# Banded attention pairs: the fourth step's turned weights split ahead of the next exponentials and of the weight piece, the first pair's gate product and projection rows moved

**Profile.** How to read it: one execution, slowest core, us unless ns; L and a number is a source line. 1 busy time by engine, 2 the same in 40 slices (tenths; PEclk the granted TensorE clock), 3 DMA queues, 4 the chain that set the end, 5 groups by cost and what they waited for, 6 DMA issues and landing times.

```text
span 2788.0 us, 38299 instructions
## 1 busy us (share of the span) xinstructions
PE 2709.5 (97%) x14052; PEld 2265.0 (81%) x14052; DVE 1629.9 (58%) x2483; ACT 1136.5 (41%) x1774; POOL 238.2 (9%) x312
## 2 busy tenths in 40 slices
PE   8999999999999999999998999999999998999997
PEld 7888888888888888888877888888788887877776
DVE  5656466666566454442477544435567777467775
ACT  5323155554232242221355423223455555345553
POOL 0000000000000120000021000000212112021111
PEclk9999999999999999999999999999999999999999
DMA  5444421123444433333311233323111111111112
GB/s 177 132 138 138 146 76 53 45 68 102 136 128 133 150 113 103 93 98 98 95 39 39 82 99 96 97 95 90 54 57 49 45 56 34 53 50 39 54 39 68
DMA packets 332459, 240.78 MB, mean 86 GB/s; under 512 B 9424, under 2 KB 310608, under 8 KB 332240
## 3 DMA queue, kind: packets, MB, share of 16 engines
q1 hardware_dynamic: 321168, 205.50, 24.8%
q0 software_dynamic: 11200, 34.09, 4.3%
HBM read 231.96 MB, written 2.10 MB: 84 GB/s over the span
## 4 chain that ended last, share of the span: by engine, by line
PE 87%; DVE 6%; ACT 4%; issue 2%; DMA 0%; POOL 0%; ACTq 0%; DVEq 0%; SPq 0%; POOLq 0%
PE ps L463 25%; PE ps L465 25%; PE ps L464 25%; PE ps L777 2%; PE ps L1316 2%; PE ps L1147 2%; ACT apr L2046 1%; PE ps L1120 1%; PE ps L892 1%; DVE wl L458 1%; PE ps L896 1%; DVE bw_pt_l L2758 1%; ACT sw_pr L1788 1%; DVE tmp L512 1%; DVE x L2324 1%
## 5 line engine op out<-in xcount | busy, mean ns | idle before, releaser
L463 PE MATMUL ps<-act_h,wl 128*128 128x512 f32 x2224 | 888.0, 399 | 11.4 <-DVE act_l L2269 8.9
L465 PE MATMUL ps<-act_h,wh 128*128 128x512 f32 x2224 | 868.7, 391 | 0.0
L464 PE MATMUL ps<-act_l,wh 128*128 128x512 f32 x2224 | 868.1, 390 | 0.0
L458 DVE TENSOR_TENSOR wl<-raw,wh 128x1024 fp32r<-128x1024 f32 x382 | 468.9, 1242 | 336.5 <-ACT wh L454 333.7
L454 ACT ACTIVATE wh<-raw 128x1024 fp32r<-128x1024 f32 x382 | 393.9, 1052 | 458.0 <-PE ps L465 355.0
L463 PEld LDWEIGHTS ps<-act_h,wl 128*128 128x128 f32 x2224 | 419.0, 188 | 101.8 <-DVE wl L458 9.4
L465 PEld LDWEIGHTS ps<-act_h,wh 128*128 128x128 f32 x2224 | 418.5, 188 | 89.0
L464 PEld LDWEIGHTS ps<-act_l,wh 128*128 128x128 f32 x2224 | 419.2, 188 | 86.3 <-issue 4.3
L463 PE MATMUL ps<-h_h,wl 128*128 (+1 forms) x704 | 273.9, 389 | 0.0
L464 PE MATMUL ps<-h_l,wh 128*128 (+1 forms) x704 | 273.9, 389 | 0.0
L465 PE MATMUL ps<-h_h,wh 128*128 (+1 forms) x704 | 273.9, 389 | 0.0
(11 more groups left out here) (331 smaller groups left out, 3836.2 us busy)
## 6 DMA issues: line engine op xcount, KB each, us to landing
raw<-in_ffn_w_gate_up SPq DMA_DIRECT2D x176, 512.0 KB, 4.0
raw<-in_ffn_w_down SPq DMA_DIRECT2D x88, 512.0 KB, 3.8
raw<-in_a_w_in SPq DMA_DIRECT2D x32, 512.0 KB, 4.2
wmod<-in_w_mod POOLq DMA_DIRECT2D x48, 256.0 KB, 3.3
xc<-in_w_mod POOLq DMA_DIRECT2D x48, 256.0 KB, 3.4
raw<-in_sb_w_in SPq DMA_DIRECT2D x24, 512.0 KB, 3.8
raw<-in_b_w_in SPq DMA_DIRECT2D x20, 512.0 KB, 3.8
raw<-in_w_o SPq DMA_DIRECT2D x16, 512.0 KB, 3.8
```

The lines of the kernel that those rows point to most:

```text
L458: dve.tensor_tensor(wl[:, slot, :], raw[:, slot % RAWS, :], f32(wh[:, slot, :]), ALU.subtract).then_inc(lo_done[slot], 1)
L463: pe.matmul(bank, w_lo, r_hi, start=start, stop=False, skip_group_check=skip)
L464: pe.matmul(bank, w_hi, r_lo, start=False, stop=False, skip_group_check=skip)
L465: return pe.matmul(bank, w_hi, r_hi, start=False, stop=stop, skip_group_check=skip)
```

**Timings so far.**

| | us |
|---|---|
| median of 3 runs (lowest, highest) | 2789.05 (2787.81, 2789.89) |
| the profiled execution | 2790.41 |
| its span | 2788.0 |
| PE busy in the span | 2709.5 (97%) |
| DVE busy | 1629.9 (58%) |
| ACT busy | 1136.5 (41%) |
| POOL busy | 238.2 (9%) |

**Computes.**

```python
def block(args):
    s_band = jnp.einsum('bqhgd,bjhd->bhgqj', qb, kb).astype(f32) * ATTN_SCALE
    s_band = jnp.where(mask, s_band, NEG_INF)
    s_ctx = jnp.einsum('bqhgd,bjhd->bhgqj', qb, kc).astype(f32) * ATTN_SCALE
    p = sink_softmax(jnp.concatenate([s_ctx, s_band], axis=-1)).astype(vb.dtype)
    return (jnp.einsum('bhgqj,bjhd->bqhgd', p[..., :n_ctx], vc)
            + jnp.einsum('bhgqj,bjhd->bqhgd', p[..., n_ctx:], vb))
...
out_x = ox.swapaxes(0, 1).reshape(B, S, B_WIDTH) * jax.nn.silu(gx)
```

**Change tried.** Three things move, and nothing is added or removed:

- In step 3 of every pair, `p_hi(c, 3, 0)` on ACT goes ahead of the next exponential, and `p_lo(c, 3, 0)` on DVE goes ahead of `split_lo` of the gate piece. The same is done in step 0 of pair 0.
- In pair 0 the last four parts of the gate projection on PE, which stood ahead of `turned(0, 0, 0)`, are parted: two ahead of it, two behind it.
- In pair 0 the tanh on ACT and the gate product on DVE go from step 2 to step 1.

```diff
                     else:
-                        gate(c, range(4, 8))
+                        gate(c, range(4, 6))
                     turned(c, 0, 0)
                     if c:
                         values(c - 1, 1, 1)
+                    else:
+                        gate(c, range(6, 8))
...
+                        ahead = j == 3 or c == j == 0
+                        if j == (2 if c else 1):
+                            gate(c)
                         if j == 2:
-                            gate(c)
                             if c < 7:
                                 q_hi(c + 1)
...
+                        if ahead:
+                            p_hi(c, j, 0)
                         if nxt:
                             exponential(*nxt, 0)
-                        p_hi(c, j, 0)
+                        if not ahead:
+                            p_hi(c, j, 0)
...
-                        if j == 2:
+                        if j == 2 and c:
                             gate(c)
                         if nxt:
                             bound(*nxt)
+                        if j == 3 or c == j == 0:
+                            p_lo(c, j, 0)
                         if j == 0 and c < 7:
                             split_lo(dve, *(loop_half(st, 2 * (c % 2), (c + 2) // 2) if c < 6 else loop_half(st, 3, 3)))
                         if j == 1 and c < 7:
                             sine(c + 3, 0)
+                        if j == 1 and c == 0:
+                            gate(c)
...
-                        p_lo(c, j, 0)
+                        if j in (1, 2) or c and j == 0:
+                            p_lo(c, j, 0)
```

**Predicted.** PE, busy 97% of the span, was taken as the bound. −2.1 − 1.1 − 2.2 − 0.45 + 6.0 + 1.0 + 1.2 = +2.35 us, plus 2 for the clock, together +4.4: median 2793.5 us, range 2784.5 to 2802.

**Effect.** New time over old: 1.0042, so close to no change.

| | before | changed |
|---|---|---|
| median of 6 runs, us (lowest, highest) | 2789.47 (2787.81, 2790.28) | 2802.12 (2797.43, 2803.28) |
| span of the profiled execution, us | 2788.0 | 2801.1 |
| ratio to before (95% interval) | | 1.0042 (1.0032 to 1.0052) |

The changed kernel is slower by 0.42%, 12 us by the ratio. That is the first rival's result (2795.5 to 2803), not the 2793.5 of the likeliest case, and it lies at the upper end of the stated range, 2784.5 to 2802: the median is 0.1 us above it, the ratio on the 2789.05 of before gives 2800.8.

A forecast was written before the change was run, and what follows sets the result against it.

The forecast's parts named there:

- the first rival: Late loads make PE wait and the clock falls two to four times: 2795.5 to 2803 us; 31 in 100.
- the likeliest case: Late loads make PE idle in step 0, with one new clock fall: 2793.5 us; 40 in 100.
- Pair 0, steps 0 to 2: Pair 0 on PE: moved projection matmuls and the earlier gate product let `turned(0, 3, 0)` start 2.1 us early.
- Step 3: Each pair's step 3: `turned(c, 3, 1)` 2.25 us after `turned(c, 3, 0)`; 1.1 us gained in pair 0, 0.44 in pairs 1 to 5.
- The loads: SP issues both loads 3.35 us after T, the start of `turned(c, 3, 0)`, instead of 1.80.
- From `turned(0, 3, 1)` to `turned(1, 0, 1)`: Pair 0 into pair 1: 10.3 us instead of 10.75, the clock's recovery mostly spent on waiting; −0.45 us.
- D: Time from issue of a pair's loads to landing: taken as 6.0 us, with 5.3 and 6.6 as ends.
- The idle of step 0 in pairs 2 to 5: PE idles 2.0 us before `turned(c, 0, 1)`: +6.0 us for pairs 2, 4 and 5, +1.0 for pair 3.
- from landing to `turned` I take 3.2: From the query piece's landing to `turned(c + 1, 0, 1)`: 3.2 us, with a `split_lo` of 1.22.
- Pair 6: Pair 6 waits for the first piece of its two, which lands sooner: +1.2 us, ends 0 and 2.
- The clock: One clock fall counted for pair 1's new idle place of 2.7 us: +2 us.
- The rival's rule: From the Trainium skill: a kernel's clock went down again after every wait for a DMA, the cost paid in each tile.

The follow-up runs named there:

- the first dose: Kernel before, SyncE only waiting ahead of gate piece n until `p_lo(n - 2, 3, 0)` is through: 2791.54 us, ratio 1.0011.
- pair 0's part alone: Kernel before with only the change to steps 0 to 2 of pair 0, step 3 as before on both engines: 2787.85 us, ratio 0.9995.
- step 3's part alone: Kernel before with only the change to step 3 of all pairs, on ScalarE and VectorE: 2803.7 us, ratio 1.0056.
- the new loads under the kernel before: Kernel before with only SyncE's loads reordered, query piece n + 1 ahead of gate piece n: 2787.91 us, ratio 0.9996.
- SyncE's new order under the changed kernel: Changed kernel with query piece n + 1 loaded ahead of gate piece n from n = 1 on: 2780.58 us, ratio 0.9971.

**Why the prediction was right in its mechanism and short in its size.**

**Pair 0, steps 0 to 2: right.** `turned(0, 3, 0)` was predicted 2.1 us early; it starts at 2517.19 instead of 2518.97, 1.8 us, or 1.9 once the 0.1 us is counted by which this run entered the stage later. The 1.08 us for the gate product are gone. The 1.04 us before `turned(0, 1, 1)` were said to stay and became 1.59. That is the size of the part that DVE gives back, which the sum had booked as 0.4 us.

**Step 3: right.** Step 3 was predicted at 2.25 us and took 2.23 (pair 0) and 2.24 (pair 1).

**The loads: right in their cause.** Predicted at T + 3.35, issued at T + 3.30, and ACT's wait grew from 1.74 to 3.90 us. Holding the loads alone makes a loss of the same kind, and freeing them alone takes the loss away.

**From `turned(0, 3, 1)` to `turned(1, 0, 1)`: wrong by 1.8 us.** Forecast 10.3 us, measured 2531.50 − 2519.42 = 12.08. The landing took 7.71 us from the issue at 2520.48 (ACT went on at 2528.19), not 6.0, beyond the longest D of before, 6.62.

**The idle of step 0 in pairs 2 to 5: mis-sized.** The sum had 2.0 us in each. Measured were 2.17, 3.17, 3.08 and 1.05, 9.5 us together against 8.0. The step that failed there is "from landing to `turned` I take 3.2": it took 4.12 us in pair 2 (2565.32 − 2561.20), 3.77 in pair 3, 3.94 in pair 4 and 3.20 in pair 5. In pairs 2 to 4 `split_lo` meets POOL's product and takes 2.27, 1.94 and 2.10 us instead of 1.22. The row of before that had shown it (2.14 us, in the earlier trace rows) was treated as an exception. In pair 5 DVE starts first; then it keeps its 1.23 us, and it is POOL's product that takes longer, 2.19 instead of 1.28 us:

```profile
2664.04 1.23 DVE L458 TENSOR_TENSOR wl<-raw,wh 128x1024 fp32r<-128x1024 f32 x1 [1.73 <-ACT wh L454]
...
2664.20 2.19 POOL L713 TENSOR_TENSOR tmp<-tmp 128x512 f32<-128x512 f32 x1 [1.45 <-DMA tmp<-tmp]
```

The Trainium skill, SBUF — State Buffer, section Who interferes with whom, says that a DVE instruction with two SBUF inputs contends with a GpSimd instruction that reads SBUF, that the port pair they share is an exclusive lock, and that the order of issue decides which of the two blocks. The rows agree: in pair 2 DVE starts 0.09 us behind POOL's 1.28 us and ends within 0.2 us of where it would had it begun after it, and in pair 5 the roles are changed.

**D, from issue to landing: right on average, for a reason that does not hold.** In pairs 2 to 5 it was 5.49, 6.84, 6.58 and 5.27 us, on average the 6.0 of the sum. But the prediction took the row swap for what makes D long, because the earlier trace rows show one and the earlier trace rows don't. The trace of before has the swap in pair 2 as well, as far behind its loads as in pair 3 (3.82 and 3.84 us):

```profile
2557.35 2.01 POOL L398 DMA_DIRECT2D tmp<-tmp  x4 [17.93 <-ACT tmp L1900]
```

D was 5.26 there and 6.41 in pair 3, so the swap alone does not decide it. D goes by pair: before it was 6.62, 5.26, 6.41, 5.19 and 5.30 us in pairs 1 to 5, and in the changed kernel 7.71, 5.49, 6.84, 6.58 and 5.27. Only pairs 1 and 4 grew by more than 1 us with the swap closer behind the loads.

**Pair 6: +1.2 forecast, +0.7 measured, in another place.** Its first piece landed 4.0 us after the issue and no idle came before `turned(6, 0, 1)`. One step later PE idles 1.37 us before `turned(6, 1, 1)`, where before it was 0.68. Counted from `turned(6, 0, 1)`, DVE came 0.5 us later out of the `split_lo` of that piece, and lost 0.2 us more beside POOL's product.

**The clock: the largest miss.** The sum had one fall at 2 us. There were three, 2.3, 2.7 and 2.6 us, 7.7 us together. The forecast had put "two to four falls" into the first rival, with 31 in 100, and that is what happened: 2795.5 to 2803, measured 2802.1. That the time still fell at the end of the range is owed to this rival, not to the sum. The idle places that were 2.7 and 2.0 us on paper turned out 4.28, 3.17 and 3.08 us in pairs 1, 3 and 4, so the two misses hang together: D (in pairs 1, 3 and 4) and the collision made the places longer, and the clock fell at these three. The rival's rule, a fall behind every such wait, held in three of five; that pair 0's place bore it out was misread too, since PE waits there for `p_lo` and not for a DMA.

Put together, from the positions of `turned` in both traces: −2.9 up to `turned(0, 3, 1)`, five times −0.45 in step 3, +10.3 from `turned(c, 3, 1)` to `turned(c + 1, 0, 1)` (net of the old fall, which is gone), +7.7 by the three new falls, and the rest, +0.3, of which pair 6 has +0.7 and pair 5's step 1 −0.3: +13.1 us, the difference of the spans.

What stays open: what decides whether the clock falls at a shorter idle place. Behind 2.08 us it fell (before), behind 2.07 it fell in one run (the first dose) and not in another (pair 0's part alone), behind 2.17 it did not (changed), behind 1.98 it did (pair 0's part alone). Behind the 1.50 us of pair 0 it fell in two runs (step 3's part alone, and the new loads under the kernel before) and not behind the 1.51 of before. Open too is why D goes by pair, and why it was 7.71 us in pair 1.

**What to carry to other kernels.**

Where an instruction is put behind another, look for what its end releases, and on that queue for what stands behind the release: here a move that gains PE 0.45 us a pair held a buffer 1.5 us longer, and SyncE's single order let that hold back a second load whose buffer had long been free. Before moving work on an engine, free the loads of each other (issue first what is first awaited and whose buffer is free first); then the same move gained instead of losing. A wait that grows costs more than its growth where the clock falls with it: all ten idle places of 3 us or more in these traces (in three kernels) had a fall, at 2.3 to 2.7 us on top where it was measured, while shorter ones had it only at times. So size the longest new idle place, not only their sum.

**What the runs showed of the hardware that was not expected.**

- A `split_lo` of 1.22 us on DVE took 2.27 us when a product on POOL had started 0.09 us ahead of it, and a product of 1.28 us on POOL took 2.19 us when `split_lo` had started 0.16 us ahead, so a shift of a load by 1.5 us moved one engine into another's way.
- The time from the issue of two pieces of 512 KB each, issued together, to the start of ACT's work on the second ranged from 5.3 to 7.7 us in the changed kernel and from 5.2 to 6.6 us before, beside a swap of 64 KB blocks issued by POOL in every pair. Pairs 1 and 3 were the long ones in both.
- Three idle places of 3.1 to 4.3 us put the clock to 0.50 and each cost 2.3 to 2.7 us on top of their own length; in the run with SyncE's new order under the changed kernel, where no idle place of the stage is over 1.6 us, it stayed at 1.00 throughout. But it fell behind 1.50 us in two other runs, so 1.6 us is no safe bound.
